# A hybrid decoder layer on eight cores: tokens and the first modulation weights in one transfer

## The chip, the cores and the metric

The kernel runs on the eight cores of one Trainium2 chip. Each core runs the same program on its own 32 of the 256 tokens; nothing passes between the cores. A core has TensorE (PE in the profile; its weight loads are PEld), VectorE (DVE), ScalarE (ACT), GpSimd (POOL), SyncE (SP) and 16 DMA engines. The time is the device time in microseconds (us) of the slowest core.

## The reference, cut to what matters

One decoder layer in float32 for 256 tokens of width 1024. The modulation vector is computed from a condition `c`, the two mixers (eight latent-attention heads and eight block-attention heads) read the same modulated input, and the channel mixer looks up 16 of 16384 experts for each token and head.

```python
mod = (jax.nn.silu(c) @ w_ada[l] + b_ada[l])[:, None, :]
sh_a, sc_a, gt_a, sh_f, sc_f, gt_f = jnp.split(mod, N_MOD, axis=-1)
h = rmsnorm(x, g_mix[l]) * (1.0 + sc_a) + sh_a
z = h @ w_in[l]
...
y = jnp.concatenate([o_mla, o_moba], axis=-1) @ w_out[l]
x = x + gt_a * y
h = rmsnorm(x, g_ffn[l]) * (1.0 + sc_f) + sh_f
x = x + gt_f * peer_ffn(h, w_pq[l], peer_keys[l], peer_u[l], peer_v[l])
return rmsnorm(x, g_final)
```

`w_ada` is a matrix of 1024 x 6144 numbers, 25 MB. Each core also fetches, for its own 32 tokens, 128 expert rows for each of them from a table of 134 MB.

## The kernel before, in words

Every core loads all weights. A weight is stored in the order in which it is used, so that each of the 128 partitions (rows of SBUF) receives one contiguous row of a transfer.

The first stage needs three things. `CONST` (208 KB, rows of 1664 bytes) holds small vectors, the identity, the bias rows, the mask and the positions; ScalarE's queue loads it (line 413). `XT` (1 MB, rows of 8 KB) holds the tokens, transposed; SP's queue loads it first (line 329). `w_ada` is cut into 48 chunks, and two chunks side by side make one pair of 1 MB with rows of 8 KB. SP loads the 24 pairs through a ring of five slots (`load_ada`, line 322): three slots are in `ADA`, two lie where other tiles are placed at other times (`EARLY_ADA`, where `W_MV` comes afterwards, and `LATE_ADA`, over `W_Q` once that is used). TensorE raises `s_used` by one for each chunk it has used. From pair 5 on, SP waits before it issues pair m until `s_used` has reached 2(m - 4), that is until pair m - 5 has left its slot.

An engine runs its instructions in the order of the program, and so does SP: a transfer of SP whose wait is not over holds back all transfers written behind it. SP's order is the tokens, pairs 0 to 4 (issued at once), pairs 5, 6 and 7 (each behind its wait), then `W_C`, `W_MK`, `W_Q`, `BT`, `W_UKV`, `W_UQ` at once, `W_MV` behind `s_used` of 16, `W_OUT` behind the normalised latents, `KEYS` and pairs 8 to 12 behind `s_uq`, further pairs, the four parts of `W_PQ`, and the last pairs.

On TensorE the order is: bias rows out of `CONST` (line 808, needs `SELV`, which VectorE copies from `CONST` at line 550, and `SILUR`), the two chunks of pair 0 (line 821), eight matmuls over the squared tokens (line 835, squares by ScalarE at line 418), the mask and the core's own tokens (lines 839 and 842), and then chunks 2 to 15 as their pairs land. The products with `W_C` (line 868), `W_MK` and `W_Q` follow.

GpSimd gathers expert rows of 8 KB by 28 indirect transfers (line 386) and 8 of half rows (line 395) into the ring `G` of ten slots; VectorE and TensorE consume them to the end.

Of the kernel before, what the change touches and what calls it, by code (L numbers as in the profile page):

```python
# [25 lines left out]
P = 128  # L26
CORES = 8
T = 256
# [3 lines left out]
D = 1024  # L32
KD = D // P
# [28 lines left out]
REFERENCE_ORDER = (1, 0, 2, 4, 3, 5)  # L62
G_FFN, G_FINAL = 6, 7
VECTORS = 8
ADA_CHUNKS = 6 * KD
ADA_FIRST = 2 * KD
PAIR = 2
RING = 5
RING_OWN = 3
# [32 lines left out]

def ada_slot(m):

    return m % RING, m // RING + 1


def half_place(table, pick):
# [3 lines left out]
    return (WHOLE + behind) % GATHER_RING, half, WHOLE + behind - GATHER_RING  # L112


def build(nc, const, bias, xT, w_ada, w_ckv, w_mk, w_q, w_mv, w_uq, w_ukv, w_out,
          w_pq, keys, uv_tab, out):
    base = (nc.sbuf_base + 63) // 64 * 64

    def place(name, at, shape, dt=F32):

        return nc.alloc_sbuf_tensor_at(name, shape, dt, offset=base + 4 * at)
# [33 lines left out]

    G = place("G", 15360, [P, GATHER_RING, 2 * D])

    ADA = place("ADA", 35840, [P, RING_OWN, PAIR * D])
    XT = place("XT", 41984, [P, KD, T])
    KM = place("KM", 44032, [P, PAIRS, T])  # L160

    H2 = place("H2", 41984, [P, DQ])
# [82 lines left out]
    def ada_tile(m):  # L245

        slot = ada_slot(m)[0]
        if slot < RING_OWN:
            return ADA[:, slot, :]
        return (EARLY_ADA if m * PAIR < ADA_FIRST else LATE_ADA)[:, slot - RING_OWN, :]  # L250

    def quarter(j):
        return slice(j * OWN, (j + 1) * OWN)

    with ExitStack() as ctx:
        PS = ctx.enter_context(nc.psum_tensor("PS", [P, 8, 512], F32))

        def sem(name):
            return ctx.enter_context(nc.semaphore(name))


        s_const, s_x, s_bias = (sem(n) for n in ("s_const", "s_x", "s_bias"))
        s_ada = [sem(f"s_ada{i}") for i in range(RING)]
# [51 lines left out]
        @block.sync  # L315
        def _(sp):
            def load_ada(m):
                if m >= RING:
                    sp.wait_ge(s_used, PAIR * (m - RING + 1))
                if m * PAIR == ADA_FIRST:  # L320
                    sp.wait_ge(s_zq, 1)
                sp.dma_start(ada_tile(m), w_ada[m]).then_inc(s_ada[ada_slot(m)[0]], 16)

            def load_pq(h):
                for a in range(2):
                    sp.dma_start(W_PQ[:, h, 4 * a:4 * a + 4, :].rearrange("p k n -> p (k n)"), w_pq[h, a])\
                        .then_inc(s_wpq[h][a], 16)

            sp.dma_start(XT[:], xT).then_inc(s_x, 16)
            for m in range(ADA_FIRST // PAIR):  # L330
                load_ada(m)
            sp.dma_start(W_C[:], w_ckv).then_inc(s_wc, 16)
            for a in range(2):
                sp.dma_start(W_MK[:, 2 * a:2 * a + 2].rearrange("p i k n -> p (i k n)"), w_mk[a]).then_inc(s_wmk[a], 16)
            for a in range(2):
                sp.dma_start(W_Q[:, 4 * a:4 * a + 4, :].rearrange("p k n -> p (k n)"), w_q[a]).then_inc(s_wq[a], 16)
            sp.dma_start(BT[:], bias).then_inc(s_bias, 16)
            sp.dma_start(W_UKV[:], w_ukv).then_inc(s_wukv, 16)
            sp.dma_start(W_UQ[:], w_uq).then_inc(s_wuq, 16)
            sp.wait_ge(s_used, ADA_FIRST)  # L340
            for a in range(2):
                sp.dma_start(W_MV[:, 4 * a:4 * a + 4, :].rearrange("p k n -> p (k n)"), w_mv[a]).then_inc(s_wmv[a], 16)

            sp.wait_ge(s_ckvn, CKV)
            sp.wait_ge(s_trig, 1)
            for a in range(2):
                sp.dma_start(W_OUT[:, 4 * a:4 * a + 4, :].rearrange("p k n -> p (k n)"), w_out[a]).then_inc(s_wout[a], 16)

            sp.wait_ge(s_uq, 1)
            sp.dma_start(KEYS[:], keys).then_inc(s_keys, 16)  # L350
            for m in range(ADA_FIRST // PAIR, 5 * KD // PAIR):
                load_ada(m)
            for h in range(PER):
                load_pq(h)
            for m in range(5 * KD // PAIR, ADA_CHUNKS // PAIR):
                load_ada(m)
            sp.wait_ge(s_res, 1)
            sp.dma_start(out, RES[:]).then_inc(s_out, 16)
            sp.wait_ge(s_out, 16)
# [41 lines left out]
        def _(act):  # L401
# [15 lines left out]
            for k in range(KD):  # L417
                A(SQ[:, k, :], XT[:, k, :], ACT.Square).then_inc(s_xsq, 1)
            act.wait_ge(s_xss, 1)
# [9 lines left out]
            for k in range(1, KD, 2):  # L429
                A(XT[:, k, :], XT[:, k, :], ACT.Identity, scale=GAIN1[:, k:k + 1], bias=SHIFT1[:, k:k + 1])\  # L430
                    .then_inc(s_ha, 1)
# [104 lines left out]
        def _(dve):  # L536
# [3 lines left out]
            def step(ins):  # L540

                ins.then_inc(s_dve, 1)
                done[0] += 1
                dve.wait_ge(s_dve, done[0])
# [38 lines left out]
            step(V.reciprocal(RS[:], RS[:]))  # L583
            step(V.tensor_tensor(XT[:], XT[:], RS[:].unsqueeze(1).broadcast_to([P, KD, T]), ALU.mult))

# [19 lines left out]
            for k in range(0, KD, 2):  # L605
                V.tensor_scalar(XT[:, k, :], XT[:, k, :], GAIN1[:, k:k + 1], SHIFT1[:, k:k + 1], ALU.mult, ALU.add)\
                 .then_inc(s_hd, 1)
# [192 lines left out]
        def _(pe):  # L800
# [3 lines left out]
            def select_row(v, o, stop):  # L804

                n = VECTORS * Q4
                r = slice(R_ROWS, R_ROWS + n)
                return mm(o, SELV[r, v * Q4:(v + 1) * Q4, :].rearrange("p j t -> p (j t)"), SMALL[r, :],  # L808
                          start=True, stop=stop)

            def modulation(v, part=range(KD)):

                if 0 in part:
                    select_row(v, PS[:, ADA_BANK[v], 0:DQ], False)
                for k in part:
                    m, side = divmod(v * KD + k, PAIR)
                    slot, filled = ada_slot(m)
                    if side == 0:
                        pe.wait_ge(s_ada[slot], 16 * filled)
                    for j in range(Q4):  # L820
                        ins = mm(PS[quarter(j), ADA_BANK[v], 0:DQ], SILUR[:, k, :], ada_tile(m)[:, side * D + j * DQ:side * D + (j + 1) * DQ],  # L821
                                 start=False, stop=(k == KD - 1))
                    ins.then_inc(s_used, 1)
# [5 lines left out]
            ins.then_inc(s_grow, 1)  # L829
            pe.wait_ge(s_silur, 1)  # L830
            modulation(SC_A, range(2))
            pe.wait_ge(s_ones, 1)
            for k in range(KD):
# [6 lines left out]
            for k in range(KD):  # L840
                j, a = divmod(k, HALVES)
                ins = mm(PS[quarter(j), 6, a * P:(a + 1) * P], XT[:, k, 0:OWN], IDENT, start=True, stop=True)
            ins.then_inc(s_xor, 1)
            modulation(SC_A, range(2, KD))

            def transposed_row(v):
# [3 lines left out]
                ins.then_inc(s_mcol, 1)  # L850

            modulation(SH_A, range(KD // 2))
            transposed_row(0)
            modulation(SH_A, range(KD // 2, KD))
# [329 lines left out]
```

## Time and profile before

| what | value |
|---|---|
| median of 3 runs | 262.83 us (262.11 to 263.81) |
| the profiled execution's own time | 260.9 us |
| its span, slowest core (core 4) | 259.1 us |
| spans of the eight cores | 258.0 to 259.1 us |
| moved by DMA | 83.53 MB, mean 322 GB/s |
| busy: PE, PEld, DVE, ACT, POOL | 62%, 34%, 36%, 13%, 15% |
| DMA packets | 11535 |

The span runs from the first to the last instruction of a core; the profiled execution's time is the span and what lies around it. A busy share is an average over stages. The row of slices on the page shows each engine's share in 40 equal parts of the span. "DMA" there and in the windows is the mean busy share of the 16 DMA engines, and GB/s is what they moved. A DMA's time "to landing" runs from its issue to its completion.

### The profile page before, as it was taken

How to read it: one execution, taken by the hardware profiler on the slowest of the kernel's cores; microseconds unless marked ns; L12 is line 12 of the kernel's file. 1: busy time of each engine (PE TensorE's matmuls, PEld its weight loads, DVE VectorE, ACT ScalarE, POOL GpSimd, SP SyncE). 2: the span in 40 equal slices, each digit the busy share in tenths (PEclk: the TensorE clock that was granted, in tenths of full speed). 3: DMA queues.
4: the chain of work that ended last, by engine and by line, in shares of the span. 5: the costliest groups of instructions: out<-in, count | busy, mean ns of one | idle time of the engine just before them, and what ended most of it. 6: DMA issues, size and time to landing. Idle time of an engine off the chain costs nothing.

```text
span 259.1 us, 3294 instructions; the slowest of 8 cores (258.0 to 259.1 us)
## 1 busy us (share of the span) xinstructions
PE 159.9 (62%) x1381; PEld 88.7 (34%) x1381; DVE 92.4 (36%) x239; ACT 33.8 (13%) x78; POOL 39.7 (15%) x62
## 2 busy tenths in 40 slices
PE   0698659999999989979567960233240505050852
PEld 0364228688774422345245520101020202020421
DVE  0618020041022020023007999544343434354623
ACT  1603021200151210130010202000000000000020
POOL 2000010000000000000000473060614232633000
PEclk9999658999999988999955575575557555556595
DMA  7999999999999999999999999999999999999960
GB/s 204 307 325 319 354 336 359 341 326 356 324 363 326 333 336 357 335 312 316 329 341 352 349 358 320 345 339 344 340 352 341 334 320 338 344 341 317 320 222 20
DMA packets 11535, 83.53 MB, mean 322 GB/s; under 512 B 1280, under 2 KB 1536, under 8 KB 2816
## 3 DMA queue, kind: packets, MB, share of 16 engines
q1 hardware_dynamic: 6192, 49.55, 56.6%
q0 software_dynamic: 5184, 33.56, 38.0%
q8 instruction: 11, 0.18, 0.3%
q10 hardware_dynamic: 144, 0.21, 0.3%
q14 instruction: 4, 0.03, 0.0%
HBM read 83.18 MB, written 0.13 MB: 322 GB/s over the span
## 4 chain that ended last, share of the span: by engine, by line
DMA 50%; PE 35%; DVE 6%; issue 3%; POOL 2%; SPq 1%; POOLq 1%; ACT 1%; DVEq 0%
DMA G<-uv_tab,EXPERT 24%; DMA G<-uv_tab,HALF_ROW 7%; DMA W_C<-w_ckv 6%; DMA LATE_ADA<-w_ada 6%; PE PS L886 5%; DMA W_PQ<-w_pq 5%; PE PS L821 4%; PE PS L1081 4%; PE PS L868 3%; PE PS L959 3%; DMA CONST<-const 3%; PE PS L835 2%; POOL G L386 2%; DVE G L779 1%; PE PS L1021 1%
## 5 line engine op out<-in xcount | busy, mean ns | idle before, releaser
L1081 PE MATMUL PS<-G,WSEL 128*32 128x256 f32 x256 | 28.4, 609 | 67.2 <-DVE WSEL L785 64.8
L779 DVE CUSTOM_DVE_ANT_0 G<-G,PS 128x1024 f32<-128x1024 f32 x32 | 39.0, 1221 | 43.7 <-DMA G<-uv_tab,EXPERT 41.6
L386 POOL DMA_INDIRECT G<-uv_tab,EXPERT x28 | 28.5, 1019 | 120.8 <-DVE EXPERT L726 74.1
L1081 PEld LDWEIGHTS PS<-G,WSEL 128*32 128x32 f32 x256 | 10.3, 161 | 84.8 <-DVE WSEL L785 71.2
L821 PE MATMUL PS<-ADA,SILUR 128*32 128x256 f32 x240 | 20.7, 482 | 4.2 <-DMA ADA<-w_ada 4.2
L959 PE MATMUL PS<-W_MV,XT 128*128 128x512 f32 x32 | 17.2, 655 | 0.0
L886 PE MATMUL PS<-XT,W_MK 128*128 128x256 f32 x64 | 14.2, 381 | 0.0
L821 PEld LDWEIGHTS PS<-ADA,SILUR 128*32 128x32 f32 x240 | 8.0, 131 | 16.1 <-issue 8.7
L523 ACT ACTIVATE GE<-DOT 128x4 f32<-128x4 f32 x8 | 1.6, 205 | 88.4 <-DVE DOT L779 88.4
L886 PEld LDWEIGHTS PS<-XT,W_MK 128*128 128x128 f32 x64 | 12.1, 190 | 1.7
L808 PE MATMUL PS<-CONST,SELV 32*128 32x256 f32 x16 | 6.9, 548 | 9.1 <-DVE SELV L550 9.1
L821 PE MATMUL PS<-LATE_ADA,SILUR 128*32 128x256 f32 x112 | 8.9, 426 | 5.7 <-DMA LATE_ADA<-w_ada 5.7
L1044 PE MATMUL PS<-W_PQ,H2T 128*32 128x128 f32 x128 | 7.7, 421 | 2.7 <-DMA W_PQ<-w_pq 2.7
L868 PE MATMUL PS<-XT,W_C 128*128 128x256 f32 x32 | 8.6, 435 | 0.8 <-DMA W_C<-w_ckv 0.8
L395 POOL DMA_INDIRECT G<-uv_tab,HALF_ROW x8 | 8.0, 1004 | 6.9 <-PE PS L1081 4.8
L959 PEld LDWEIGHTS PS<-W_MV,XT 128*128 128x128 f32 x32 | 5.6, 197 | 7.0 <-issue 6.9
L868 PEld LDWEIGHTS PS<-XT,W_C 128*128 128x128 f32 x32 | 7.1, 224 | 2.4 <-DMA W_C<-w_ckv 1.2
L808 PEld LDWEIGHTS PS<-CONST,SELV 32*128 32x128 f32 x16 | 3.5, 250 | 11.1 <-DVE SELV L550 9.1
L1044 PEld LDWEIGHTS PS<-W_PQ,H2T 128*32 128x32 f32 x128 | 5.7, 168 | 4.4 <-DMA W_PQ<-w_pq 2.1
L821 PEld LDWEIGHTS PS<-LATE_ADA,SILUR 128*32 128x32 f32 x112 | 3.1, 114 | 12.0 <-DMA LATE_ADA<-w_ada 7.5
L681 DVE COPY PT<-PS 128x512 f32<-128x512 f32 x1 | 0.7, 692 | 16.4 <-PE PS L997 16.4
L372 POOL COPY W_KR<-W_C 128x256 f32<-128x256 f32 x1 | 0.6, 552 | 36.1 <-DMA W_C<-w_ckv 36.1
(212 smaller groups left out, 187.8 us busy)
## 6 DMA issues: line engine op xcount, KB each, us to landing
ADA<-w_ada SPq DMA_DIRECT2D x15, 1024.0 KB, 13.6
LATE_ADA<-w_ada SPq DMA_DIRECT2D x7, 1024.0 KB, 10.7
W_Q<-w_q SPq DMA_DIRECT2D x2, 2560.0 KB, 31.4
W_OUT<-w_out SPq DMA_DIRECT2D x2, 2048.0 KB, 27.7
W_PQ<-w_pq SPq DMA_DIRECT2D x4, 1024.0 KB, 13.6
W_UQ<-w_uq SPq DMA_DIRECT2D x1, 2304.0 KB, 43.4
EARLY_ADA<-w_ada SPq DMA_DIRECT2D x2, 1024.0 KB, 21.0
W_MK<-w_mk SPq DMA_DIRECT2D x2, 1024.0 KB, 19.5
```

What stands on the lines that cost most here:

```text
L386: pool.indirect_dma_start(G[:, slot, :], None, uv_tab, bass.IndirectOffsetOnAxis(ap=EXPERT[:, pick:pick + 1], axis=0), bounds_check=EXPERT ...
L395: pool.indirect_dma_start(G[:, slot, half * D:(half + 1) * D], None, uv_tab.rearrange("e (two d) -> (e two) d", two=2), bass.IndirectOffse ...
L779: V.tensor_tensor_reduce(g, g, hrep, 1.0, 0.0, ALU.mult, ALU.add, DOT[:, pick:pick + 1]).then_inc(s_dot, 1)
L808: return mm(o, SELV[r, v * Q4:(v + 1) * Q4, :].rearrange("p j t -> p (j t)"), SMALL[r, :], start=True, stop=stop)
L821: ins = mm(PS[quarter(j), ADA_BANK[v], 0:DQ], SILUR[:, k, :], ada_tile(m)[:, side * D + j * DQ:side * D + (j + 1) * DQ], start=False, stop ...
L835: ins = mm(PS[:, 2, 0:T], ONES[:], SQ[:, k, :], start=(k == 0), stop=(k == KD - 1))
L868: ins = mm(PS[:, 2, i * T:(i + 1) * T], W_C[:, k, i * P:(i + 1) * P], XT[:, k, :], start=(k == 0), stop=(k == KD - 1))
L886: ins = mm(PS[:, 4 + i // 2, i % 2 * T:(i % 2 + 1) * T], W_MK[:, i, k, :], XT[:, k, :], start=(k == 0), stop=(k == KD - 1))
L959: ins = mm(PS[:, bank, :], XT[:, k, n * P:(n + 1) * P], W_MV[:, k, :], start=(k == 0), stop=(k == KD - 1))
L1021: ins = mm(PS[quarter(j), 5, 0:DQ], OT[:, a, quarter(q)], W_OUT[:, k, j * DQ:(j + 1) * DQ], start=(k == 0), stop=(k == KD - 1))
L1044: ins = mm(PS[quarter(s), 6, c], H2T[:, a, quarter(j)], W_PQ[:, h, k, s * P:(s + 1) * P], start=(k == 0), stop=(k == KD - 1))
L1081: ins = mm(PS[quarter(j), 4, 0:DQ], WSEL[:, b % 2, r, :], g[:, j * DQ:(j + 1) * DQ], start=(pick == 0), stop=(pick == SLOTS - 1))
```

## The change

The tokens and pair 0 become one input, `first`, with rows of 16 KB: 8 KB of pair 0, then 8 KB of tokens. One transfer of 2 MB on SP's queue takes the place of two of 1 MB. In SBUF the third slot of the ring and `XT` already lay side by side; they are now the tile `FIRST`. Pair 0 sits in that slot, so the slots of all other pairs move round by one: pairs 1 and 2 go to `EARLY_ADA`, 3 and 4 to `ADA`, 5 to `FIRST`. Whether and for what a pair waits stays as it was. The remaining 23 pairs are read from `w_ada` without its first pair. TensorE waits for pair 0 on `s_x`, the semaphore of the whole transfer.

```diff
 def ada_slot(m):
-    return m % RING, m // RING + 1
+    return (m + RING_OWN - 1) % RING, (m if m % RING == 0 else m + RING) // RING
...
-    ADA = place("ADA", 35840, [P, RING_OWN, PAIR * D])
-    XT = place("XT", 41984, [P, KD, T])
+    ADA = place("ADA", 35840, [P, RING_OWN - 1, PAIR * D])
+    FIRST = place("FIRST", 39936, [P, PAIR * D + KD * T])
+    XT = FIRST[:, PAIR * D:].rearrange("p (k t) -> p k t", t=T)
...
+        if slot == RING_OWN - 1:
+            return FIRST[:, 0:PAIR * D]
...
-                sp.dma_start(ada_tile(m), w_ada[m]).then_inc(s_ada[ada_slot(m)[0]], 16)
+                sp.dma_start(ada_tile(m), w_ada[m - 1]).then_inc(s_ada[ada_slot(m)[0]], 16)
...
-            sp.dma_start(XT[:], xT).then_inc(s_x, 16)
-            for m in range(ADA_FIRST // PAIR):
+            sp.dma_start(FIRST[:], first).then_inc(s_x, 16)
+            for m in range(1, ADA_FIRST // PAIR):
                 load_ada(m)
...
-                    if side == 0:
+                    if m == 0:
+                        pe.wait_ge(s_x, 16)
+                    elif side == 0:
                         pe.wait_ge(s_ada[slot], 16 * filled)
...
-            "xT": f(A(x)[0][order].reshape(T, KD, P).transpose(2, 1, 0)),
+            "first": np.concatenate([ada[0], A(x)[0][order].reshape(T, KD, P).transpose(2, 1, 0).reshape(P, -1)], axis=1),
```

SP's queue from the start of the program, with what each transfer waits for; a shape is partitions x numbers of 4 bytes. Before:

```order
L329 DMA XT<-xT 128x2048
L322 DMA ADA<-w_ada 128x2048 x3
L322 DMA EARLY_ADA<-w_ada 128x2048 x2
L322 DMA ADA<-w_ada 128x2048 [waits s_used] x3
L332 DMA W_C<-w_ckv 128x2304
```

And now:

```order
L332 DMA FIRST<-first 128x4096
L325 DMA EARLY_ADA<-w_ada 128x2048 x2
L325 DMA ADA<-w_ada 128x2048 x2
L325 DMA FIRST<-w_ada 128x2048 [waits s_used]
L325 DMA EARLY_ADA<-w_ada 128x2048 [waits s_used] x2
L335 DMA W_C<-w_ckv 128x2304
```

Five pairs used to be issued at once behind the tokens; now the tokens with pair 0, and four pairs behind them, are issued at once. The three pairs with a wait, and `W_C` behind them, stand where they stood.

TensorE from its start, before:

```order
L808 MATMUL PS<-CONST,SELV 128x256 [waits s_selv]
L808 MATMUL PS<-CONST,SELV 128x256
L808 MATMUL PS<-CONST,SELV 128x256 [waits s_silur]
L821 MATMUL PS<-ADA,SILUR 32x256 [waits s_ada0]
L821 MATMUL PS<-ADA,SILUR 32x256 x7
L835 MATMUL PS<-SQ,ONES 128x256 [waits s_xsq,s_ones]
```

And now:

```order
L811 MATMUL PS<-CONST,SELV 128x256 [waits s_selv]
L811 MATMUL PS<-CONST,SELV 128x256
L811 MATMUL PS<-CONST,SELV 128x256 [waits s_silur]
L826 MATMUL PS<-FIRST,SILUR 32x256 [waits s_x]
L826 MATMUL PS<-FIRST,SILUR 32x256 x3
L826 MATMUL PS<-FIRST,SILUR 32x256 [waits s_x]
L826 MATMUL PS<-FIRST,SILUR 32x256 x3
L840 MATMUL PS<-SQ,ONES 128x256 [waits s_xsq,s_ones]
```

The order of the work is the same; pair 0 and the squares now hang on one semaphore.

## Rows read from the trace of the kernel before

**Rows 1.** The page: DMA share and GB/s in 40 slices, and DMA queues.

```profile
DMA  7999999999999999999999999999999999999960
...
q1 hardware_dynamic: 6192, 49.55, 56.6%
...
q10 hardware_dynamic: 144, 0.21, 0.3%
```

**Rows 2.** Windows of core 4: stretch, length, engines, then PEclk, DMA share, GB/s.

```profile
2.00:250.00 248.00, 156.95 (x1355) 87.71 (x1355) 90.29 (x232) 32.66 (x77) 38.26 (x40) 0.76 0.99 335
...
79.00:89.00 10.00, 10.00 (x28) 4.53 (x28) 1.69 (x8) 2.46 (x9) 0.00 (x0) 1.00 1.00 335
```

**Rows 3.** The chain of waits in order of time: start, length, what.

```profile
22.49 15.45 DMA W_C<-w_ckv
...
252.88 1.12 PE PS L1081 x8
```

**Rows 4.** DMA issues of core 4: line's tile, queue, count, KB each, us to landing.

```profile
XT<-xT SPq DMA_DIRECT2D x1, 1024.0 KB, 7.4
...
CONST<-const ACTq DMA_DIRECT2D x1, 208.0 KB, 7.6
```

**Rows 5.** The same rows of core 2.

```profile
XT<-xT SPq DMA_DIRECT2D x1, 1024.0 KB, 9.2
...
CONST<-const ACTq DMA_DIRECT2D x1, 208.0 KB, 9.4
```

**Rows 6.** Timeline of core 4: start, length, engine, line, operation, count.

```profile
8.32 0.68 DVE L550 COPY SELV<-CONST 32x1024 f32<-32x1024 f32 x1 [8.32 <-DMA CONST<-const]
...
9.06 2.92 PE L808 MATMUL PS<-CONST,SELV 32*128 32x256 f32 x6 [9.06 <-DVE SELV L550]
...
11.91 1.94 PE L821 MATMUL PS<-ADA,SILUR 128*32 128x256 f32 x16
...
13.78 5.35 PE L835 MATMUL PS<-SQ,ONES 128*128 128x256 f32 x16
...
13.91 8.54 SPq L322 DMA_DIRECT2D ADA<-w_ada  x3
```

**Rows 7.** Tile ADA on core 4's SP queue, windows with pair 0 and pair 6.

```profile
L322 SPq DMA_DIRECT2D ADA<-w_ada x1: 426/426/426, 1.2 to 1.2; - x1
...
DMA to landing us min/median/max: 10.0/10.0/10.0
...
L322 SPq DMA_DIRECT2D ADA<-w_ada x1: 328/328/328, 21.3 to 21.3; - x1
```

**Rows 8.** Windows of core 4 at the start, columns as in group 2.

```profile
1.00:2.00 1.00, 0.00 (x0) 0.00 (x0) 0.00 (x0) 0.84 (x1) 0.94 (x17) 1.00 0.41 66
...
5.00:8.00 3.00, 0.00 (x0) 0.00 (x0) 0.00 (x0) 0.00 (x0) 0.00 (x0) 1.00 0.95 246
...
0.00:23.00 23.00, 13.94 (x105) 9.10 (x106) 8.12 (x19) 7.87 (x15) 1.41 (x22) 1.00 0.91 283
...
0.00:26.20 26.20, 15.57 (x122) 9.67 (x122) 10.40 (x20) 7.87 (x15) 1.41 (x22) 1.00 0.92 290
```

**Rows 9.** Core 1: a window from the start, and its timeline.

```profile
0.00:27.00 27.00, 15.57 (x122) 9.60 (x122) 10.39 (x20) 7.88 (x15) 1.41 (x22) 1.00 0.90 284
...
9.07 0.69 DVE L550 COPY SELV<-CONST 32x1024 f32<-32x1024 f32 x1 [9.07 <-DMA CONST<-const]
...
13.58 1.94 PE L821 MATMUL PS<-ADA,SILUR 128*32 128x256 f32 x16 [0.85 <-DMA ADA<-w_ada]
...
22.85 1.19 SPq L322 DMA_DIRECT2D ADA<-w_ada  x2
```

**Rows 10.** Core 4's SP queue later, and the landing of tile W_OUT.

```profile
58.22 0.97 SPq L347 DMA_DIRECT2D W_OUT<-w_out  x2
...
DMA to landing us min/median/max: 24.8/27.7/30.6
...
79.06 0.33 SPq L350 DMA_DIRECT2D KEYS<-keys  x1
```

More of the change, by code:

```diff
@@ L112, in half_place, with build @@
     return (WHOLE + behind) % GATHER_RING, half, WHOLE + behind - GATHER_RING
-def build(nc, const, bias, xT, w_ada, w_ckv, w_mk, w_q, w_mv, w_uq, w_ukv, w_out,
+def build(nc, const, bias, first, w_ada, w_ckv, w_mk, w_q, w_mv, w_uq, w_ukv, w_out,
           w_pq, keys, uv_tab, out):
@@ L1148 @@
     const[R_ROWS:R_ROWS + VECTORS * Q4, C_SMALL:] = rows.reshape(VECTORS * Q4, DQ)
+    ada = f(A(w_ada)[0].reshape(KD, P, 6, D)[:, :, list(REFERENCE_ORDER)].transpose(2, 0, 1, 3)
+            .reshape(ADA_CHUNKS // PAIR, PAIR, P, D).transpose(0, 2, 1, 3).reshape(-1, P, PAIR * D))
     shared = {
-        "w_ada": f(A(w_ada)[0].reshape(KD, P, 6, D)[:, :, list(REFERENCE_ORDER)].transpose(2, 0, 1, 3)
-                   .reshape(ADA_CHUNKS // PAIR, PAIR, P, D).transpose(0, 2, 1, 3).reshape(-1, P, PAIR * D)),
+        "w_ada": f(ada[1:]),
         "w_ckv": f(chunks(w_ckv)), "w_mk": f(w_mk.reshape(2, P, -1)), "w_q": parts(w_q, 2),
@@ L1171 @@
             "bias": f(bias.reshape(P, HEADS // Q4, T)),
-            "xT": f(A(x)[0][order].reshape(T, KD, P).transpose(2, 1, 0)),
+            "first": np.concatenate([ada[0], A(x)[0][order].reshape(T, KD, P).transpose(2, 1, 0).reshape(P, -1)], axis=1),
         })
-    names = ("const", "bias", "xT", "w_ada", "w_ckv", "w_mk", "w_q", "w_mv",
+    names = ("const", "bias", "first", "w_ada", "w_ckv", "w_mk", "w_q", "w_mv",
              "w_uq", "w_ukv", "w_out", "w_pq", "keys", "uv_tab")
```

## The prediction, on record before the changed kernel was run

> **What bounds the kernel now.** I read the page's slices first. The DMA share stands at 9 tenths or more in every slice but the first and the last two [rows 1]. The window from 2 to 250 us says it in one row: mean DMA share 0.99 at 335 GB/s, while TensorE's matmuls fill 157 of 248 us [rows 2]. The chain of waits does hand over to TensorE and back, but where it names a DMA, the transfer is late because of the bytes queued ahead of it. `W_C` is issued at 22.49 us and takes 15.45 us to land [rows 3]; its own 1.18 MB would need 3.5 us at 335 GB/s. The last matmuls that wait for gathered rows start at 252.88 us [rows 3]. So the end is the start of the stream, plus 83.5 MB at about 335 GB/s, plus a tail of some 9 us from the stream's end. A change moves the time only if it changes the number of bytes, the rate, the first bytes or the tail, or if it lets the stream run dry. The question here is therefore not how early TensorE starts, but whether SP still issues pairs 5, 6 and 7 before the queue is empty.
>
> **What the change removes.** One transfer of 43, with its 128 rows and 16 completion packets: the 6192 packets of SP's queue are 43 transfers with 144 packets each, so one row is one packet, whatever its length [rows 1]. The bytes stay. Do rows of 16 KB move faster than rows of 8 KB? `W_OUT` has rows of 16 KB. It is issued at 58.22 us, its two halves land 24.8 and 30.6 us after their issues [rows 10], and from 79 to 89 us, where only `W_OUT` is left in the queue, the rate is 335 GB/s, the same as the mean [rows 2]. So the gain in rate is 0. The removed issue (about 0.4 us of SP) [rows 7] lies ahead of pairs that wait in the queue anyway: 0.
>
> **What the change delays.** This is the part that I had not expected from the diff. `CONST` goes through ScalarE's queue with 128 rows of 1.7 KB, a fifth of the tokens' bytes. Yet it lands 0.2 us after the tokens, 7.6 against 7.4 us [rows 4]. On core 2, where the tokens took 9.2 us, it took 9.4 [rows 5]. It follows the tokens from core to core. What explains it is that a DMA engine takes one row of each queue in turn: 8 short rows of `CONST` on each engine pass no sooner than 8 rows of the other queue. If those 8 rows are 16 KB each, `CONST` needs the time of 2 MB and no longer of 1 MB. The 2 MB are what tokens and pair 0 are today, and pair 0 lands at 1.2 + 10.0 = 11.2 us [rows 7]. So `CONST` should land 0.15 us later, at about 11.35 us, where `SELV` starts at 8.32 us today [rows 6]: 3.0 us later. The tokens land 3.0 us later too.
>
> The Trainium skill speaks against this step. Its page "DMA: Bandwidth & Descriptors", section "SWDGE vs HWDGE vs iDMA", calls a packet, "the DMA engine's context-switching boundary", something of "≤4096 B preferably". If that held here, 16 KB rows would be cut in four, `CONST` would land no later than today, and the sum below would have no shift in it; the end would be the same. I go by the rows, in which each row is one packet and `CONST` keeps pace with rows of 8 KB.
>
> On TensorE the bias rows then start at 9.06 + 3.0 = 12.1 us instead of 9.06, and take 2.92 us as before [rows 6]. Pair 0 (landed at 11.2) follows at 14.9 us instead of 11.91 without a wait of its own. The squares of the tokens take ScalarE about 2.5 us from 11.5 us on and are ahead of their matmuls (13.78 + 3.0 = 16.8 us) [rows 6]. So the whole chain of TensorE moves by 3.0 us: pair 5, issued at 13.91 today, goes at 16.9 us; pair 6, issued at 21.3 [rows 7], goes at 24.3 us; pair 7 and `W_C` (22.49) [rows 3] at about 25.1 and 25.5 us.
>
> **Is the delay covered?** The tokens, pairs 0 to 4 and `CONST` are 6.50 MB. By the windows 23.0 us x 283 GB/s = 6.51 MB have passed at 23.0 us; with pair 5, 7.55 MB, the point is just before 26.2 us (26.2 x 290 = 7.60) [rows 8]. An issue at 0.75 us gives first bytes in the window from 1 to 2 us, at 66 GB/s, which is about 0.2 us of streaming: a latency of about 1.0 us [rows 8]. Pair 5, issued at 16.9 us, has its bytes ready at 17.9 us for a stream that needs them at 23.0: cover of 5.1 us. Pair 6, issued at 24.3 us, is ready at 25.3 us for 26.2 us: cover of 0.8 us, where it is 3.9 us today. Pair 7 adds 3.1 us of stream, so it and `W_C` have more. The cover of pair 6 is the tight place of the whole forecast.
>
> Core 1 is worse off. Pair 0 lands there late enough for TensorE to have waited 0.85 us and to start it at 13.58 us [rows 9]. `CONST` with it: `SELV` at 13.6 instead of 9.07 us, pair 0's matmuls 0.74 + 2.92 us later at about 17.2 us, a shift of 3.6 us. Pair 6 goes at 22.85 + 3.6 = 26.5 us, ready at 27.5; the 7.55 MB are through at about 26.6 us (27.0 x 284 = 7.67) [rows 9]. The stream of core 1 would run dry for 0.8 us. Its span is 258.1 us against 259.1 us of the slowest core, so even that stays below the time.
>
> **Later places.** `W_C` keeps its place in the queue, so it still lands at about 38 us, and the projections start where they did. The next hand-over from TensorE to SP is `KEYS` with pairs 8 to 12, issued at 79.06 us, while the second half of `W_OUT` lands at 58.6 + 30.6 = 89.2 us [rows 10]: 9 us of cover, if the projections slipped. The ring's slots are other ones but each pair waits for the same count, so nothing else moves. Without cover in these places each us of delay would be a us of time.
>
> **The sum.** Rate 0, bytes 0, packets 0, delay of `CONST` 3.0 us covered by 3.9: 0 for the slowest core. On the profiled execution's own scale that is 260.9 us again, with a span of 259.1. The median of the runs is 262.8, which is 0.7% above the profiled execution; I forecast on that scale: 262.8 us.
>
> **The rivals.** *The stream runs dry (slower).* If the shift of TensorE on the slow cores is more than 3.9 us, pair 6 comes too late and every us beyond is paid in full. For it: pair 0 of core 1 landed 2.4 us after that of core 4, so landings scatter; the 16 engines don't finish at the same moment, and a landing waits for the last. Against it: a slow start delays the stream's need as well as the landing. A shift of 5.3 us would cost 1.4 us: 264.2 us. It would take a shift of 6.5 us to reach 1%. Chance 0.16.
>
> *`CONST` keeps its time.* If long rows are cut and `CONST` lands at 8.3 us or earlier, TensorE waits only for the joint transfer: pair 0's matmuls start at 11.91 us as today, the squares end near 14 us, and pair 6 goes within 1 us of today. The time is again 262.8 us. Chance 0.14.
>
> *A gap goes (faster).* From 5 to 8 us the stream makes 246 GB/s instead of 335 [rows 8], just where the tokens end and pair 0 begins. If the border between two transfers is the cause and not the traffic of eight cores starting together, one border less gives back 3.0 x (335 - 246) / 335 = 0.8 us: 262.0 us. Against it: later borders lie in windows at the mean rate [rows 2]. The same page of the Trainium skill, section "Anatomy of one DMA", puts a fixed cost of about 2.0 us on each transfer; by that rule the sum would be 262.8 - 2.0 = 260.8 us. This trace doesn't agree for transfers that are queued behind others: its DMA share of 0.99 [rows 2] runs across some 40 of them. Chance 0.10.
>
> The forecast itself (the delay is there and is covered) has 0.60.
>
> **Range and chances.** The bounds are 0.8 us below, a shift beyond the cover of 1.4 us above, and the scatter of the median, whose three runs span 262.1 to 263.8. That makes 261.5 to 264.5 us. About 1% (2.6 us) is what a measurement of this kernel can tell from no change. Faster by more than that needs more than the gap can give: 0.03. Slower by more than that needs a shift of TensorE of 6.5 us, or inputs that lie less well in memory: 0.05. Within 1%: 0.92.
>
> **What would show it.** `SELV` (line 553 now) starting near 11.4 us, not 8.3, and `CONST` landing within 0.3 us of the joint transfer, show the turn by rows. Pair 5 issued near 16.9 us and `W_C` near 25.5 us show the shift. A DMA share near 1.0 in the windows from 23 to 28 us shows the cover; a window at half share there shows the stream dry, and the end should then move by as much. `W_C` landing near 38 us closes the case. The forecast is wrong if the rate of the stream differs (the window from 2 to 250 us not at 335 GB/s), which no step here foresees.

## The result, and the profile after

The changed kernel takes 264.62 us (median of 6 runs, 263.79 to 265.5). Against the kernel before, in the same session, the ratio is 1.0073, with a 95% interval of 1.0048 to 1.0098: slower by 0.7%, about 1.9 us. A second measurement in a later session gave 1.0067 (1.0044 to 1.0090). The forecast was no change, 262.8 us, in a range up to 264.5 us. In some executions, whatever the kernel, the cores of one die or both run some per cent longer at a lower granted clock, and all ratios here leave such executions out.

The page of the changed kernel, for its slowest core (core 3 in this execution), first, and the row of GB/s of the kernel before. The other rows of before are in [rows 1]:

```profile
span 262.8 us, 3293 instructions; the slowest of 8 cores (257.0 to 262.8 us)
...
DMA  6999999999999999999999999999999999999960
GB/s 189 249 352 338 289 298 355 327 331 344 333 339 327 340 361 332 349 322 322 312 325 348 335 357 332 328 343 344 345 340 337 319 345 338 347 317 340 312 234 20
...
q1 hardware_dynamic: 6048, 49.55, 56.9%
q10 hardware_dynamic: 144, 0.21, 0.4%
```

```profile
GB/s 204 307 325 319 354 336 359 341 326 356 324 363 326 333 336 357 335 312 316 329 341 352 349 358 320 345 339 344 340 352 341 334 320 338 344 341 317 320 222 20
```

The 144 packets of one transfer are gone, 6048 instead of 6192. The row of DMA shares still looks full: the page's slices of 6.6 us hide the loss. But the GB/s show two slices of 289 and 298 from 26 to 39 us (354 and 336 before); between the first two slices and the last two the rate is otherwise 312 or more.

DMA issues of core 4, which answer to [rows 4], and its timeline, which answers to [rows 6]:

```profile
FIRST<-first SPq DMA_DIRECT2D x1, 2048.0 KB, 10.4
CONST<-const ACTq DMA_DIRECT2D x1, 208.0 KB, 10.6
```

```profile
11.38 0.68 DVE L553 COPY SELV<-CONST 32x1024 f32<-32x1024 f32 x1 [11.38 <-DMA CONST<-const]
12.11 2.92 PE L811 MATMUL PS<-CONST,SELV 32*128 32x256 f32 x6 [12.11 <-DVE SELV L553]
14.96 1.93 PE L826 MATMUL PS<-FIRST,SILUR 128*32 128x256 f32 x16
...
16.96 0.33 SPq L325 DMA_DIRECT2D FIRST<-w_ada  x1
...
24.48 1.19 SPq L325 DMA_DIRECT2D EARLY_ADA<-w_ada  x2
...
25.71 0.65 SPq L335 DMA_DIRECT2D W_C<-w_ckv  x1
```

`CONST` again lands 0.2 us after the transfer beside it, now at 11.38 instead of 8.32 us. Pair 5 goes at 16.96, pair 6 at 24.48 and `W_C` at 25.71 us, within 0.3 us of the forecast 16.9, 24.3 and 25.5.

Yet the cover that was forecast for these times was not there. First core 4, for which the forecast was made, from 26 to 29 us (stretch, length, busy times of PE, PEld, DVE, ACT, POOL, granted clock, DMA share, GB/s):

```profile
26.00:27.00 1.00, 1.00 (x14) 0.49 (x14) 1.00 (x1) 0.00 (x0) 0.00 (x0) 1.00 0.58 115
27.00:28.00 1.00, 1.00 (x24) 0.51 (x20) 1.00 (x1) 0.00 (x0) 0.00 (x0) 1.00 0.99 287
28.00:29.00 1.00, 1.00 (x18) 0.33 (x6) 0.51 (x2) 0.00 (x0) 0.00 (x0) 1.00 0.85 336
```

The rate falls at 26 us, where the forecast had the queued bytes through. But pair 6, issued at 24.48 us, has it back at full only at 28 us. Then core 6, which lost most, microsecond by microsecond, with its issues of pairs 6 and 7 ahead:

```profile
25.77 1.19 SPq L325 DMA_DIRECT2D EARLY_ADA<-w_ada  x2
```

```profile
25.00:26.00 1.00, 1.00 (x27) 0.67 (x22) 1.00 (x2) 0.99 (x2) 0.00 (x0) 1.00 0.92 385
26.00:27.00 1.00, 1.00 (x24) 0.71 (x20) 1.00 (x1) 0.37 (x1) 0.00 (x0) 1.00 0.39 164
27.00:28.00 1.00, 1.00 (x13) 0.29 (x2) 0.97 (x2) 0.00 (x0) 0.00 (x0) 1.00 0.50 49
28.00:29.00 1.00, 1.00 (x21) 0.64 (x24) 1.00 (x1) 0.00 (x0) 0.00 (x0) 1.00 1.09 98
29.00:30.00 1.00, 1.00 (x21) 0.40 (x14) 0.80 (x2) 0.00 (x0) 0.00 (x0) 1.00 0.35 90
30.00:31.00 1.00, 0.33 (x2) 0.09 (x2) 0.17 (x1) 0.00 (x0) 0.00 (x0) 1.00 0.89 360
```

Pair 6 is issued at 25.77 us, 0.2 us before the rate falls. But the stream does not go on 1.0 us later: it stays at 164, 49, 98 and 90 GB/s for four microseconds and is back at full rate only at 30 us, 4.2 us after the issue. From 26 to 30 us 0.40 MB pass where 335 GB/s would bring 1.34. That is 2.8 us of stream. The other cores have the same shape: on the eight cores the first microsecond with 320 GB/s or more behind the dip begins 2.9 to 4.5 us after pair 6 is issued.

How much a core loses follows, with some scatter, the time at which its SP reaches `W_C`. On core 0, with `W_C` at 24.82 us, nothing is lost in this window; core 6, with `W_C` at 27.01 us, is the worst (core 1, at 27.32 us, loses somewhat less). Core 6 before, then cores 6 and 0 of the changed kernel, windows of 8 us:

```profile
24.00:32.00 8.00, 4.70 (x46) 1.89 (x50) 1.41 (x3) 0.00 (x0) 0.00 (x0) 0.69 1.02 342
```

```profile
24.00:32.00 8.00, 6.33 (x102) 3.54 (x100) 5.39 (x6) 2.34 (x4) 0.00 (x0) 1.00 0.78 232
```

```profile
24.00:32.00 8.00, 5.40 (x76) 2.33 (x68) 3.75 (x4) 0.18 (x1) 0.00 (x0) 1.00 0.94 352
```

Over the eight cores the mean of this window is 346 GB/s before and 292 after, and 339 and 316 in the window from 32 to 40 us. That is 0.43 + 0.18 = 0.61 MB less, 1.8 us at 338 GB/s. The mean span of the cores grows by as much, from 258.5 to 260.4 us. From 40 to 240 us the mean rates are 338.5 and 338.3 GB/s. So the whole loss of bytes lies between 24 and 40 us. The products with `W_C` start at 39.7 us on average instead of 38.3.

### The profile page after: what moved, and what is told of

Same layout as the page of the kernel before. It is cut to its first block, busy times and chain, and to the rows that moved or that the text cites. A ratio compares the mean times of both kernels' runs of the same rounds, so it can differ in the third digit from the quotient of the medians.

```text
span 262.8 us, 3293 instructions; the slowest of 8 cores (257.0 to 262.8 us)
## 1 busy us (share of the span) xinstructions
PE 155.9 (59%) x1381; PEld 86.9 (33%) x1381; DVE 92.2 (35%) x239; ACT 33.8 (13%) x78; POOL 39.7 (15%) x62
## 3 DMA queue, kind: packets, MB, share of 16 engines
q1 hardware_dynamic: 6048, 49.55, 56.9%
## 4 chain that ended last, share of the span: by engine, by line
DMA 51%; PE 34%; DVE 6%; issue 3%; POOL 2%; SPq 1%; POOLq 1%; ACT 1%; DVEq 0%
DMA G<-uv_tab,EXPERT 23%; DMA G<-uv_tab,HALF_ROW 7%; DMA ADA<-w_ada 6%; PE PS L891 5%; DMA W_C<-w_ckv 5%; DMA CONST<-const 5%; DMA W_PQ<-w_pq 4%; PE PS L826 4%; PE PS L1086 4%; PE PS L873 3%; PE PS L964 3%; POOL G L389 2%; PE PS L840 2%; DVE G L782 1%; PE PS L1026 1%
## 5 line engine op out<-in xcount | busy, mean ns | idle before, releaser
L964 PE MATMUL PS<-W_MV,FIRST 128*128 128x512 f32 x32 | 17.2, 656 | 0.0
L826 PE MATMUL PS<-ADA,SILUR 128*32 128x256 f32 x144 | 10.4, 398 | 7.0 <-DMA ADA<-w_ada 7.0
L891 PE MATMUL PS<-FIRST,W_MK 128*128 128x256 f32 x64 | 14.2, 381 | 0.0
L891 PEld LDWEIGHTS PS<-FIRST,W_MK 128*128 128x128 f32 x64 | 12.1, 190 | 1.7
L873 PE MATMUL PS<-FIRST,W_C 128*128 128x256 f32 x32 | 8.7, 440 | 0.9 <-DMA W_C<-w_ckv 0.9
L826 PEld LDWEIGHTS PS<-ADA,SILUR 128*32 128x32 f32 x144 | 4.0, 111 | 14.1 <-DMA ADA<-w_ada 8.9
L826 PE MATMUL PS<-EARLY_ADA,SILUR 128*32 128x256 f32 x64 | 5.5, 483 | 4.2 <-DMA EARLY_ADA<-w_ada 4.2
L964 PEld LDWEIGHTS PS<-W_MV,FIRST 128*128 128x128 f32 x32 | 5.6, 197 | 7.0 <-issue 6.9
L873 PEld LDWEIGHTS PS<-FIRST,W_C 128*128 128x128 f32 x32 | 7.1, 226 | 2.5 <-DMA W_C<-w_ckv 1.2
L826 PE MATMUL PS<-FIRST,SILUR 128*32 128x256 f32 x80 | 7.3, 485 | 0.8 <-DMA FIRST<-w_ada 0.8
```

The costliest lines, as they stand in the source:

```text
L873: ins = mm(PS[:, 2, i * T:(i + 1) * T], W_C[:, k, i * P:(i + 1) * P], XT[:, k, :], start=(k == 0), stop=(k == KD - 1))
L891: ins = mm(PS[:, 4 + i // 2, i % 2 * T:(i % 2 + 1) * T], W_MK[:, i, k, :], XT[:, k, :], start=(k == 0), stop=(k == KD - 1))
L964: ins = mm(PS[:, bank, :], XT[:, k, n * P:(n + 1) * P], W_MV[:, k, :], start=(k == 0), stop=(k == KD - 1))
```

## The experiments

Two theories stood against each other. **A**: the late `CONST` delays TensorE, SP issues pairs 6 and 7 late, and the stream runs short. **B**: the joint transfer, its 16 KB rows or the new places of the arrays cost by themselves. Each kernel was timed in five rounds beside the kernel before. Times and rates in the table are means over the eight cores of one profiled execution, in us and GB/s. The chip of 9 and 10 was a slower one (its median for the kernel before was 266.4 us), so that their rates are not to be read against the other rows; their ratios are. Where an expectation speaks of the first kernel of its call, that is experiment 1 for 2, and 5 for 6.

| kernel | SELV starts | W_C issued | 24 to 32 | 32 to 40 | ratio to before (95%) |
|---|---|---|---|---|---|
| before | 8.8 | 22.6 | 346 | 339 | |
| changed | 12.3 | 26.4 | 292 | 316 | 1.0073 (1.0048 to 1.0098) |
| 1: joint, CONST ahead | 3.6 | 22.7 | 339 | 338 | 1.0025 (1.0005 to 1.0046) |
| 2: joint array, two transfers | 8.4 | 22.5 | 339 | 340 | 1.0016 (0.9994 to 1.0038) |
| 3: separate, SELV late | 12.1 | 25.8 | 316 | 316 | 1.0035 (1.0000 to 1.0071) |
| 4: joint, W_C early | 12.4 | 3.7 | 330 | 346 | 1.0065 (1.0037 to 1.0093) |
| 5: joint, pairs 5, 6 ahead | 12.4 | 26.1 | 337 | 338 | 1.0020 (0.9998 to 1.0041) |
| 6: separate, pairs 5, 6 ahead | 8.9 | 22.7 | 351 | 337 | 1.0016 (0.9993 to 1.0039) |
| 7: separate, SELV after pair 1 | 15.4 | 29.6 | 220 | 303 | 1.0195 (1.0161 to 1.0228) |
| 8: separate, CONST in halves | 12.6 | 26.4 | 299 | 303 | 1.0063 (1.0036 to 1.0091) |
| 9: separate, CONST ahead | 3.9 | 23.0 | 337 | 326 | 1.0030 (1.0006 to 1.0054) |
| 10: joint, both cures | 3.8 | 23.1 | 334 | 334 | 1.0041 (1.0014 to 1.0067) |
| 11: separate, SELV 2 us late | 11.0 | 24.9 | 334 | 325 | 1.0033 (1.0012 to 1.0055) |
| 12: changed, again | 12.1 | 26.0 | 299 | 315 | 1.0067 (1.0044 to 1.0090) |

**1. The joint transfer with `CONST` ahead of it.**

```diff
-            act.dma_start(CONST[:], const).then_inc(s_const, 16)
+            sp.dma_start(CONST[:], const).then_inc(s_const, 16)
             sp.dma_start(FIRST[:], first).then_inc(s_x, 16)
```

> The changed kernel, but CONST is issued by SP ahead of the joint transfer instead of by ScalarE's queue. Theory A (late CONST delays TensorE, SP issues pairs 6 and 7 late, the stream runs short near 26 to 30 us): CONST lands near 4 us, the bias rows are done before the joint transfer lands near 11.3 us, pair 5 is issued near 12 us and pair 6 near 19 us, the window from 24 to 32 us is back at 340 GB/s or more on all cores, and the time is back at that of before, ratio 0.997 to 1.002. Theory B (the joint transfer with its 16 KB rows, or the new place of the arrays in memory, costs by itself): it stays slower, ratio 1.005 to 1.010, and the window stays below 320 GB/s on several cores.

Issues and a window of core 1:

```profile
FIRST<-first SPq DMA_DIRECT2D x1, 2048.0 KB, 11.8
CONST<-const SPq DMA_DIRECT2D x1, 208.0 KB, 2.8
```

```profile
24.00:32.00 8.00, 4.44 (x56) 1.84 (x52) 3.07 (x4) 0.00 (x0) 0.00 (x0) 0.85 0.99 338
```

`CONST` lands in 2.8 us, the window stands at 335 to 343 GB/s on the eight cores, the short stretch is gone and most of the loss with it, though the 16 KB rows are still there. Pair 6 went later than the 19 us that I expected, because the squares wait for the tokens in the same transfer. The ratio, 1.0025, lies slightly above the expected 1.002.

**2. The joint array in two transfers.**

```diff
-            sp.dma_start(FIRST[:], first).then_inc(s_x, 16)
+            sp.dma_start(FIRST[:, PAIR * D:], first[:, PAIR * D:]).then_inc(s_x, 16)
+            sp.dma_start(FIRST[:, 0:PAIR * D], first[:, 0:PAIR * D]).then_inc(s_first, 16)
```

> The changed kernel with its arrays, slots and tiles, but the tokens and pair 0 come in two transfers with pieces of 8 KB out of the 16 KB rows, tokens first. Theory A: CONST lands near 8.3 us again, pair 6 is issued near 21.5 us, no short stretch, ratio 0.998 to 1.002. Theory B by the place of the arrays or the slots: it stays at 1.005 to 1.010. Theory B by 16 KB rows: 1.000, as in A, so the first kernel of this call must tell these two apart.

1.0016, with an interval up to 1.0038: the new arrays, slots and tiles are not the cause of the 0.7%. `SELV` is back at 8.4 us.

**3. The kernel before with `SELV` held back until pair 0 has landed.**

```diff
             dve.wait_ge(s_const, 16)
+            dve.wait_ge(s_ada[0], 16)
```

> The kernel before, with one more wait: VectorE copies SELV only when pair 0 has landed, near 11.2 us instead of 8.3. No transfer is changed. Theory A: TensorE and SP are as late as in the changed kernel (W_C issued near 25.5 us), the window from 24 to 32 us falls to about 290 GB/s on average over the cores, and the ratio is 1.005 to 1.009. Theory B: nothing in the stream changes, ratio 0.998 to 1.002.

The ratio rests on four runs, and its interval, 1.0000 to 1.0071, holds what both theories expect. It decides nothing; the trace does. Core 5, timeline and window, then the same of core 1:

```profile
26.96 1.59 SPq L332 DMA_DIRECT2D W_C<-w_ckv  x1
```

```profile
24.00:32.00 8.00, 6.29 (x102) 3.54 (x100) 5.39 (x6) 2.30 (x4) 0.00 (x0) 1.00 0.85 265
```

```profile
24.72 0.67 SPq L332 DMA_DIRECT2D W_C<-w_ckv  x1
```

```profile
24.00:32.00 8.00, 5.31 (x76) 2.25 (x68) 3.65 (x4) 0.09 (x1) 0.00 (x0) 1.00 1.02 344
```

With separate transfers of 8 KB rows, the same late TensorE makes the same short stretch, and within one execution the core whose `W_C` goes at 24.72 us is spared while the one at 26.96 us is not. The mean of the window, 316 GB/s, is milder than the expected 290, as `W_C` goes 0.6 us earlier than in the changed kernel, and so is the ratio.

**4. The changed kernel with `W_C` issued before pair 5.**

```diff
-            for m in range(1, ADA_FIRST // PAIR):
+            for m in range(1, RING):
                 load_ada(m)
             sp.dma_start(W_C[:], w_ckv).then_inc(s_wc, 16)
+            for m in range(RING, ADA_FIRST // PAIR):
+                load_ada(m)
```

> The changed kernel, but SP issues W_C before pairs 5, 6 and 7 and not behind their waits; CONST stays late (near 11.4 us). Theory A: 1.18 MB more lie in the queue, 3.5 us of stream, so the late pairs are covered; the window from 24 to 32 us is at 340 GB/s on all cores, ratio 0.997 to 1.002. Theory B: ratio stays 1.005 to 1.010. A third possibility, that late modulation itself costs: pairs 5 to 7 land 3.5 us later still, and the ratio would be above 1.010.

The window from 24 to 32 us comes back to 330 GB/s, and yet the ratio stays at 1.0065. Taken alone that would speak for B. But the order of the stream has changed too: pairs 5 to 7 land later, and the products with `W_C` start at 41.1 us instead of 38.3. Core 1, issues and a window, before and then experiment 4:

```profile
80.22 0.33 SPq L350 DMA_DIRECT2D KEYS<-keys  x1
```

```profile
100.00:140.00 40.00, 32.32 (x431) 16.01 (x429) 6.61 (x21) 4.62 (x8) 0.00 (x0) 0.81 1.00 334
```

```profile
84.79 0.33 SPq L355 DMA_DIRECT2D KEYS<-keys  x1
```

```profile
100.00:140.00 40.00, 32.49 (x412) 15.43 (x411) 5.30 (x14) 4.62 (x8) 0.00 (x0) 0.91 0.95 316
```

`KEYS` goes 4.6 us later, and the stream runs short in a second place, between 100 and 140 us, by 18 GB/s x 40 us = 0.7 MB on this core and 0.4 MB on average. Over all cores the rate from 40 to 240 us falls from 338.5 to 335.6 GB/s: 0.6 MB or 1.7 us, as much as the ratio shows. So the first stall was cured and a later one put in its place. It is the third possibility of the expectation in kind, though not in size. To tell A from B, a cover had to be made that leaves the order alone.

**5 and 6. Pairs 5 and 6 issued at once, with and without the joint transfer.**

```diff
+    AHEAD = place("AHEAD", 6656, [P, 2, PAIR * D])
...
-                if m >= RING:
+                if m >= RING and m not in (5, 6):
...
+            sp.wait_ge(s_used, 14)
             sp.dma_start(W_UQ[:], w_uq).then_inc(s_wuq, 16)
```

The two pairs have semaphores of their own, and the place of `W_UQ` is free until it is loaded.

> The changed kernel; pairs 5 and 6 are issued at once, into the space where W_UQ comes later, and W_UQ waits for s_used of 14. The order of the stream is the same, only its cover grows by 2.1 MB, 6.3 us. CONST still lands near 11.4 to 13 us. Theory A (the stream runs short behind pair 5): the windows from 24 to 40 us are at 340 GB/s on every core, the products with W_C start near 38 us, ratio 0.998 to 1.003. Theory B (the joint transfer or the place of the arrays costs by itself): ratio 1.005 to 1.010.

> The kernel before with pairs 5 and 6 issued at once in the same way. It had no short stretch, so theory A expects no change: ratio 0.998 to 1.001. Against the first kernel of this call it tells what the joint transfer costs where the stream is covered in both: A says under 0.2%, B 0.5% or more. If the first kernels' small rest (1.0025 and 1.0016 with the joint array) is real, it shows here as 0.2%.

Core 1 of the joint kernel, timeline and window:

```profile
13.24 0.68 DVE L566 COPY SELV<-CONST 32x1024 f32<-32x1024 f32 x1 [13.24 <-DMA CONST<-const]
26.77 0.43 SPq L347 DMA_DIRECT2D W_C<-w_ckv  x1
```

```profile
24.00:32.00 8.00, 6.19 (x105) 3.61 (x108) 5.39 (x6) 2.10 (x3) 0.00 (x0) 1.00 0.98 337
```

`CONST` and TensorE are as late as in the changed kernel, and the short stretch is gone, with 2.1 MB more in the queue. The two kernels differ in the joint transfer and the slots that go with it, and their ratios are 1.0020 and 1.0016; set against each other, their runs have means of 262.55 and 262.54 us, equal within about 0.2%. So the joint transfer by itself costs nothing that can be measured, and it gives nothing. B is out as the cause of the 0.7%. Kernel 6 lies a little above the 0.998 to 1.001 that I expected, though it has no joint transfer.

**7. A double dose: `SELV` after pair 1.**

```diff
             dve.wait_ge(s_const, 16)
+            dve.wait_ge(s_ada[1], 16)
```

> The kernel before; VectorE copies SELV only when pair 1 has landed, near 14.5 us. The dose is doubled against the kernel in which it waits for pair 0. Theory A: W_C is issued near 28 to 29 us, every core runs short, the window from 24 to 32 us is near 200 GB/s, the products with W_C start near 41 to 42 us, and since the shift beyond the cover is paid in full, the ratio is 1.010 to 1.018. Theory B, or if a short stretch is made good later: at most 1.005.

1.0195 is more than expected: 5.1 us on 262.4 for a TensorE that is 6.6 us later, against 1.9 us for 3.4 us in the changed kernel. From the one to the other each us of delay costs 1.0 us. Core 3, with single microseconds of the empty stretch:

```profile
31.11 1.54 SPq L332 DMA_DIRECT2D W_C<-w_ckv  x1
```

```profile
24.00:32.00 8.00, 8.00 (x81) 5.47 (x79) 3.32 (x4) 2.65 (x4) 0.00 (x0) 1.00 0.37 140
```

```profile
30.00:31.00 1.00, 1.00 (x28) 0.67 (x20) 1.00 (x1) 0.46 (x2) 0.00 (x0) 1.00 0.00 0
32.00:33.00 1.00, 1.00 (x17) 0.55 (x20) 1.00 (x1) 0.00 (x0) 0.00 (x0) 1.00 0.88 180
33.00:34.00 1.00, 1.00 (x21) 0.40 (x13) 0.90 (x2) 0.00 (x0) 0.00 (x0) 1.00 1.01 393
```

Here the queue is empty when pair 6 is issued at 29.9 us, and full rate is there at 33 us, 3.1 us later.

**8. The kernel before with `CONST` in two halves of its columns.**

```diff
-            act.dma_start(CONST[:], const).then_inc(s_const, 16)
-            act.wait_ge(s_const, 16)
+            act.dma_start(CONST[:, 0:NCONST // 2], const[:, 0:NCONST // 2]).then_inc(s_const, 16)
+            act.dma_start(CONST[:, NCONST // 2:], const[:, NCONST // 2:]).then_inc(s_const, 16)
+            act.wait_ge(s_const, 32)
```

> The kernel before, but CONST comes in two transfers of half its columns each: 256 rows of 832 bytes instead of 128 of 1664. The bytes are the same. If a DMA engine takes one row of each queue in turn, CONST needs 16 turns of 8 KB rows and lands with pair 0, near 11.3 us and not 8.3, W_C is issued near 25.5 us, the window from 24 to 32 us is near 315 GB/s, and the ratio is 1.002 to 1.007 as with the late SELV. If turns go by bytes or by pieces of other size, CONST lands near 8.3 us and nothing changes, 0.998 to 1.002.

Core 4, DMA queues and issues, then its timeline and the landing of pair 0, issued at 1.2 us:

```profile
q10 hardware_dynamic: 288, 0.21, 0.4%
...
XT<-xT SPq DMA_DIRECT2D x1, 1024.0 KB, 8.0
```

```profile
12.72 0.69 DVE L551 COPY SELV<-CONST 32x1024 f32<-32x1024 f32 x1 [12.72 <-DMA CONST<-const]
...
DMA to landing us min/median/max: 11.4/11.4/11.4
```

The bytes are the same and the rows twice as many; `CONST` is complete 4.0 us after the tokens (12.72 against 0.75 + 8.0) and not 0.2 us, but 0.1 us after pair 0 (1.2 + 11.4 = 12.6). The packet records of the traces show the turns themselves: on core 4 of the kernel before, one batch of 16 rows of `CONST` starts about 0.5 us after the other (median), with tokens between them, and in the changed kernel about 1.0 us. So turns go by rows, and shorter rows do the same harm as longer rows beside them: 1.0063, nearly the loss of the changed kernel.

**9 and 10. `CONST` ahead in the kernel before, and both cures together in the changed one.** The diffs are those of 1 and 5.

> The kernel before, but CONST is issued by SP ahead of the tokens. CONST lands near 3.5 us, TensorE's chain then hangs on the tokens and on pair 0 and runs about 1 us earlier than before. Theory A: the stream was covered already, so more cover gives nothing: 0.998 to 1.003. If the turns beside CONST's short rows cost bandwidth at the start, it is faster, down to 0.996.

> The changed kernel with both cures: CONST issued by SP ahead of the joint transfer, and pairs 5 and 6 issued at once. Theory A: each cure alone removes the whole loss, so both together give no more than one: 0.998 to 1.003. Two separate causes would add up: 0.003 or more below either cure alone (1.0025 and 1.0020), that is below 0.9995.

1.0030 and 1.0041. Two separate causes would have added up to less than 0.9995; the cures don't add up, so nothing speaks for a second cause that they would remove. Neither kernel is faster than the one before, 10 is slower than the 1.003 that I expected at most, and in 9 `W_C` goes at 23.0 us (on the slower chip), where I expected TensorE's chain 1 us earlier than before.

**11 and 12. A smaller shift, and the changed kernel once more beside the same runs of the kernel before.**

```diff
             dve.wait_ge(s_const, 16)
+            V.reciprocal(KM[:].rearrange('p i n -> p (i n)')[:, 0:320], VEC[:, V_EPS:V_EPS + 1].broadcast_to([P, 320]))
```

> The kernel before; VectorE does one reciprocal of 128x320 ahead of SELV, about 2.2 us by the row of 128x256 in 1.74 us. It is half the shift of the changed kernel, and no wait or transfer changes. Theory A with a knee (cover of 2.4 us on average until W_C is issued after 24.9 us): SELV near 11.0 us, W_C near 24.8 us, the window from 24 to 32 us at 335 GB/s or more on most cores, ratio 0.999 to 1.003. A proportional loss (each us of shift costs 0.55 us, as the changed kernel's 1.9 for 3.4): ratio 1.0045.

> The changed kernel again, on the same chip and beside the same runs of the kernel before as the small shift. Theory A: 1.006 to 1.009 as at first, W_C issued near 26.4 us, the window from 24 to 32 us near 290 GB/s on average, with cores whose W_C went before 25 us not short of stream.

1.0033 lies between the knee's upper end and the proportional loss, and its interval holds both. The windows lose 12 x 8 + 14 x 8 = 0.21 MB, a third of the changed kernel's loss for two thirds of its shift. Core 5, whose `W_C` goes at 25.53 us, is the one most short:

```profile
24.00:32.00 8.00, 5.42 (x87) 2.73 (x80) 4.46 (x4) 0.88 (x2) 0.00 (x0) 1.00 1.00 314
```

A straight line tells more than either theory. If the cover is 1.5 us and each us beyond it is paid in full, shifts of 2.2, 3.4 and 6.6 us cost 0.7, 1.9 and 5.1 us; measured are 0.9 (0.3 to 1.4), 1.9 and 5.1 us. Experiments 3 and 8, with shifts of 3.3 and 3.8 us, lie below the line, but it runs through their intervals. Whether the loss sets in at a sharp point or softly, core by core, is not shown.

Experiment 12 gives 1.0067, as before. No core of it issued `W_C` before 25 us, so its expectation for such cores was not tested, and the rates scatter at nearly equal times: 352 GB/s on core 1 with `W_C` at 25.59 us, 326 on core 6 with 25.28.

## Why the prediction was wrong

- *The stream bounds the kernel; rate, bytes and packets give 0.* Right, within the 0.2% that the runs can tell. From 40 to 240 us the rates agree, and experiments 5 and 6 put the joint transfer at no cost and no gain. (In the window from 79 to 89 us, `KEYS` and five pairs already stand behind `W_OUT` in the queue; the rate read there stays 335 GB/s.)
- *`CONST` follows the rows beside it and lands 3 us later.* Right, and shown: 11.38 us on core 4 against 11.35 forecast, and experiment 8 shows the turn by rows with the tokens unchanged. Rows of 16 KB were each one packet here (6048 = 42 x 144), and the rival in which `CONST` keeps its time fell. The page "DMA: Bandwidth & Descriptors" of the Trainium skill (section "SWDGE vs HWDGE vs iDMA") prefers packets of at most 4096 bytes; this trace does not agree.
- *Pair 5 at 16.9, pair 6 at 24.3, `W_C` at 25.5 us.* Right to 0.3 us.
- *"Cover of 0.8 us, where it is 3.9 us today", in the sum "delay of `CONST` 3.0 us covered by 3.9".* This is the step that failed. It took the 1.0 us from the kernel's first issue to its first bytes as the lead that a late issue needs. The point at which the stream falls was right on core 4 (26.2 us forecast, 115 GB/s from 26 us on), but full rate came 3.5 us after the issue there, and 2.9 to 4.5 us after it on the eight cores. By my estimate from these figures the cover before was then not 26.2 - 21.3 - 1.0 = 3.9 us but 0.4 to 2.0 us, and the times ask for the same: about 1.5 us, with each us beyond it paid in full. A mean shift of 3.4 us over a cover of 1.5 us is the loss of 1.9 us. Why full rate takes so long to come back is not shown.
- *The slowest core decides, and core 1 has 1 us to spare.* Also wrong. Core 1 was forecast to run dry for 0.8 us; its rates from 26 to 29 us (229, 107 and 106 GB/s) leave out 1.7 us of stream. And cores 4 and 7 were slowest before, core 3 in the profile after, core 7 in experiment 12's. A landing is early or late by core from one execution to the next, so a stall has to be counted on any core, as the mean of their shifts (3.4 us) and not of one (3.0).
- *The rival in which the stream runs dry* was the one that came true, with its mechanism and place. Its price rested on the same cover: it asked for 5.3 us of shift for 1.4 us of loss, where 3.4 us of shift cost 1.9. `W_C` does not land near 38 us either: it is 38.6 on core 4, 39.6 on core 3 and 39.3 on average.
- *The gap at the border* gave nothing back that lasted. In the first 8 us the changed kernel moves more, 214 GB/s on average against 192 (0.18 MB), but by 24 us both have passed 6.8 MB. The 2.0 us that the prediction takes from the Trainium skill, page "DMA: Bandwidth & Descriptors", section "Anatomy of one DMA", are given there for transfers that GpSimd issues, and these are SP's. The runs don't agree with 2.0 us for each transfer: experiment 5, with one transfer less than 6, took as long (262.55 against 262.54 us).

What stays open: all six kernels without a short stretch, with the joint transfer (1, 5, 10), with its array alone (2) or without either (6, 9), measured above 1: 1.0016 to 1.0025 for 1, 2, 5 and 6, and 1.0030 and 1.0041 for 9 and 10. The intervals of 2, 5 and 6 include 1.000 by little, those of 1, 9 and 10 do not, and no run tells what lies behind it. No window shows where 0.2% would go. The plain means of the same runs give less, 1.0008 for 5 and 6 (262.55 and 262.54 against 262.33 us). So some 0.2% of the changed kernel's 0.7% may have nothing to do with the short stretch; the 0.5% above experiments 2 and 5 does.

## What to carry to other kernels

In a kernel that is bound by its DMA stream, work off the critical path still has a deadline: the time at which it lets the next transfer go. Count that deadline generously: on every core, with the full time that a queue needs to come back to rate (3 to 4.5 us here), and not with the delay of a first byte. And before rows are made longer or a small transfer is cut up, look at what shares the engines with it: here a small transfer with many short rows on another queue got one row in for each long one.

## What the runs showed of the hardware that I had not expected

- A queue that runs empty comes back slowly. From the issue of 1 MB to full rate it took 3.1 us in experiment 7 on core 3, where nothing moved from 29 to 31 us, and 4.2 us in the changed kernel on core 6, with 49 to 98 GB/s on the way. The kernel's first issue at 0.75 us is followed by 192 GB/s in the third microsecond and 368 in the fourth on core 4 of the kernel before, though this too differs from core to core.
- Time to land in the first microseconds goes by neighbouring cores. In the changed kernel's window from 0 to 8 us the two cores 4 and 5 move 234 and 189 GB/s, and so do the pairs 0 and 1, 2 and 3 (236 against 186 and 189), and 7 and 6 (243 against 200): one is ahead by a fifth or more. In each of the 14 traces every such pair shows it, by 11 to 34%, and which one is ahead changes from run to run.

```profile
0.00:8.00 8.00, 0.00 (x0) 0.00 (x0) 0.00 (x0) 1.28 (x1) 1.41 (x22) 1.00 0.76 234
```

```profile
0.00:8.00 8.00, 0.00 (x0) 0.00 (x0) 0.00 (x0) 1.28 (x1) 1.41 (x22) 1.00 0.73 189
```

- TensorE's granted clock on core 6 stayed at its upper level (2.4 GHz) from 24 to 32 us in the changed kernel, 1.00 against a mean of 0.69 before, where TensorE stood idle for 2.8 us until pair 5 was there at 28.00 us. The later work filled that wait. The time did not gain by it.
